# Attention tail with the decode share on chip, index projections one step ahead, first low weights behind the second feature half

## The chip, the core and the metric

The kernel runs on one core of one Trainium2 chip. The metric is device time in microseconds of one execution of the whole program, the median over several. A profile of one execution records every instruction of the five engines (PE is TensorE, DVE is VectorE, ACT is ScalarE, POOL is GpSimd, SP is SyncE, which only issues transfers here) and every DMA packet.

## What is computed

One layer of a streaming encoder, served to a prompt of 1024 frames and to a decode request of 64 frames with a cache of 512. Cut to what matters here:

```python
h = rmsnorm(x) * (1 + scale) + shift            # scale, shift, gate from silu(c) @ w_ada
a_q, a_k, a_v, a_z, i_q, i_k, i_w, b_q, b_k, b_v, b_z, g_a, g_b = split(h @ w_in)
# branch A: score = sum_h relu(i_q . i_k) * i_w ; each query keeps its best k_sel keys
#           attention with QK-norm and a relative bias over the keys that were kept
# branch B: attention over a window of 128 (own chunk and two before), with sinks
o_a = (attn_a * silu(a_z)) @ w_oa ; o_b = (attn_b * silu(b_z)) @ w_ob
y = x + gate * ((sigmoid(g_a) * o_a + sigmoid(g_b) * o_b) @ w_out)
```

Outputs are y of both requests and the keys and values that are kept.

## The kernel before

**Tiles.** Tokens are cut into nine tiles: 0 to 7 are 128 prompt frames each, tile 8 is the 64 decode frames. Every product is made in float32 precision from three matmuls (`three`, L1557): a high half and a low half of each operand, high x high, high x low, low x high. ScalarE makes high halves by a copy, VectorE or GpSimd makes low halves by subtracting the high half from the original. For the features these are HH and HL (`h_low`, L1333), for the weights WH (`w_hi`, L1009) and WL (`w_lo`, L868). The features are made in two halves of the model dimension (f = 0, 1) and in three parts of tokens each (0 to 128, 128 to 512, 512 to the end); `hl_done` counts 4 for each, so 12 after the first half, 20 when the second half lacks only its last part, and 24 at the end.

**Index projections.** `project(i, f)` (L1580) multiplies half f of tile i's features by the index weights, 12 matmuls of 324 columns. Tiles 0 to 3 have PSUM banks 0, 1, 4 and 5; tiles 4 to 8 all use bank 0 (`ibank`, L388). The first halves of tiles 0 to 3 stand between the products of the adaLN weights. Then a loop of steps i = 0 to 13 (L1697) holds, for TensorE: second halves of tiles 0 and 1 in step 0, of 2 in step 1, of 3 in step 2; for i = 4 to 8 both halves of tile i; then the transposes of tile i-1 (IN to IQT and IKT), the four score heads of tile i-1 (from tile 2 on), and woven between the heads the quarters of column piece p = i-4 (`piece`, L1659), which is the next chunk of the big projection. ScalarE's steps (L1096) are: evacuate piece i-5 (`nat_evac`, L1080: one copy, then eight squares that also sum), copy tile i's index projection from PSUM to NIDX (`idx_out`, L1040, counted by `idx_evac`), copy the transposed tile i-1 to IQT and IKT, apply relu to the score heads. VectorE splits NIDX (`idx_high`, L1340) and sums the scores; GpSimd makes the low halves of IN and, in between, the low weights of the next chunk. Its first four of these stand ahead of its loop and wait for the second adaLN transposes (`mod_pe`, L881).

**Attention.** 136 units, one per tile, branch and head (the decode tile's heads go in pairs, units 128 to 135). A step s runs on all engines: TensorE makes unit s's scores, the transposes that are listed for s in `TP` (L447), and every second step the product with V. VectorE adds the bias and finds the extreme, ScalarE takes the exponential, and both copy transposed banks; the table `EV` (L481) deals these copies out in turn. A group g is a tile and a branch; `GEND[g]` is the unit behind its last. Its sums become reciprocals on VectorE (RDEN, step GEND+1), are transposed by TensorE ("R" in TP, GEND+2), copied to RDT, stored to memory by SP (`rdd`, GEND+3) and loaded back spread over the partitions (RB, or RBX for the decode tile, GEND+4). At GEND+4 VectorE multiplies the result by the gate rows ATS (loaded from `gz`), GpSimd multiplies by RB (`ZR_AT`), and SP stores it to `attd` (`OUT_AT`).

**Output projection.** The attention result comes back from `attd` as ZST in three column groups (0 to 384, 384 to 768, and 768 to 1088, whose last 64 columns are the decode tile). ScalarE makes the high halves ZH (`attention_high`, L1167), VectorE the low halves ZL (`attention_low`, L1439). Loads of ZST 0 and 1 and of the first two weights ORAW are issued by ScalarE (`z_load`, L1175; L1203), ZST 2 by SP behind the step loop (L805), when all stores to `attd` have landed. TensorE makes the output tiles in the order of `OPROJ`: (0, 0), (0, 1), (1, 0), (1, 1), (0, 2), (1, 2), then column blocks 2 to 7 with three groups each; the fifth, (0, 2), is the first that reads group 2. GpSimd makes the low weights WOL (`wo_low`, L918), the second of them behind its step loop. The result is gated (GT), split into MH and ML, and multiplied by the last weights.

## Time and profile before

| | us |
|---|---|
| median of three runs | 1015.71 (1014.78 to 1016.16) |
| the profiled execution | 1014.79 |
| its span, first to last instruction | 1013.0 |
| TensorE busy | 953.0 (94%) |
| VectorE busy | 653.4 (65%) |
| ScalarE busy | 393.9 (39%) |
| GpSimd busy | 375.7 (37%) |

How to read it: times in the rows are microseconds from the first instruction of the span. A row of the engine's timeline gives start, duration, engine, source line, operation, what is written and read, the shape, how many were merged, and in brackets how long the engine was idle before it and what it waited for. Lines are those of the kernel before.

### The profile page before, as it was taken

The numbers are of one execution on the slowest core, as the hardware profiler recorded it, in microseconds if no ns is written. First come the engines' busy times: TensorE is split into PE (matmuls) and PEld (weight loads), VectorE is DVE, ScalarE is ACT, GpSimd is POOL, SyncE is SP. The second block draws the span as 40 slices with busy tenths as digits, with TensorE's granted clock in tenths as the row PEclk, the third lists the DMA queues.
The fourth block names the chain that finished last, engine by engine and source line by source line (L and its number), as shares of the span: only waits on it lengthen the run. The fifth ranks groups of instructions, "written<-read, shape, count | busy, mean of one in ns | idle before, by whom it ended". The sixth has DMA issues, their size and how long they took to land.

```text
span 1013.0 us, 17631 instructions
## 1 busy us (share of the span) xinstructions
PE 953.0 (94%) x6468; PEld 851.8 (84%) x6482; DVE 653.4 (65%) x1375; ACT 393.9 (39%) x1166; POOL 375.7 (37%) x420
## 2 busy tenths in 40 slices
PE   3859999999999999999999889999999879999998
PEld 2558887878789999999999767778867769999998
DVE  6563365999999999999980477665665543331111
ACT  5674566444322322122211566666655522212100
POOL 0261123222243533121233488655640325527332
PEclk9989999999999999999999799999999989999999
DMA  9830013643461323232132755433246475534242
GB/s 322 304 78 25 24 46 107 225 154 102 140 202 60 115 82 108 80 108 76 63 136 70 236 147 145 122 92 86 83 129 174 108 232 152 153 98 135 97 124 73
DMA packets 113243, 126.92 MB, mean 125 GB/s; under 512 B 13161, under 2 KB 90361, under 8 KB 113034
## 3 DMA queue, kind: packets, MB, share of 16 engines
q1 hardware_dynamic: 102754, 114.82, 36.5%
q10 hardware_dynamic: 10408, 11.01, 3.5%
q8 instruction: 52, 0.85, 0.4%
q14 instruction: 29, 0.24, 0.1%
HBM read 95.75 MB, written 36.02 MB: 130 GB/s over the span
## 4 chain that ended last, share of the span: by engine, by line
PE 81%; issue 5%; POOL 4%; DVE 3%; ACT 3%; DMA 3%; SPq 1%; ACTq 0%; POOLq 0%; DVEq 0%
PE PS L1559 20%; PE PS L1560 20%; PE PS L1561 20%; PE PS L1801 6%; PE PS L1827 5%; PE PS L1742 4%; PE PS L1656 2%; PE PS L1760 1%; PE PS L1805 1%; POOL YO L1004 1%; PE PS L1620 1%; DMA XN<-in_x_prompt 1%; DMA ZST<-attd 1%; PE PS L1568 1%; DVE HL L1338 1%
## 5 line engine op out<-in xcount | busy, mean ns | idle before, releaser
L1559 PE MATMUL PS<-HH,WH 128*128 128x384 f32 (+1 forms) x576 | 188.8, 328 | 0.0
L1561 PE MATMUL PS<-HH,WL 128*128 128x384 f32 (+1 forms) x576 | 187.9, 326 | 0.0
L1560 PE MATMUL PS<-HL,WH 128*128 128x384 f32 (+1 forms) x576 | 187.7, 326 | 0.0
L1394 DVE MAX8 M<-SC 128x8 f32<-128x384 f32 (+3 forms) x210 | 174.7, 870 | 11.6 <-DVE SC L1399 11.0
L1399 DVE MATCH_REPLACE8 SC<-M,SC 128x384 f32<-128x384 f32 (+3 forms) x210 | 179.9, 863 | 0.0
L876 POOL TENSOR_TENSOR WL<-RAW,WH 128x512 fp32r<-128x512 f32 x72 | 94.2, 1312 | 180.8 <-ACT WH L1023 180.8
L1559 PE MATMUL PS<-WH,HH 128*128 128x512 f32 (+3 forms) x288 | 110.2, 382 | 8.9 <-DVE HL L1338 8.7
L1559 PEld LDWEIGHTS PS<-HH,WH 128*128 128x128 f32 x576 | 108.1, 188 | 3.8 <-issue 3.7
L1560 PE MATMUL PS<-WL,HH 128*128 128x512 f32 (+3 forms) x288 | 108.3, 376 | 0.0
L1561 PE MATMUL PS<-WH,HL 128*128 128x512 f32 (+3 forms) x288 | 108.2, 376 | 0.0
L1560 PEld LDWEIGHTS PS<-HL,WH 128*128 128x128 f32 x576 | 108.1, 188 | 0.0
L1561 PEld LDWEIGHTS PS<-HH,WL 128*128 128x128 f32 x576 | 108.1, 188 | 0.0
L1221 ACT ACTIVATE PB<-PB,NM 128x256 f32<-128x256 f32 (+9 forms) x136 | 86.2, 634 | 25.1 <-DVE NM L1495 24.0
L1150 ACT ACTIVATE STG<-PS 128x384 f32<-128x384 f32 (+1 forms) x48 | 22.8, 475 | 155.1 <-PE PS L1561 155.1
L1559 PE MATMUL PS<-UH,MH 128*128 128x256 f32 (+1 forms) x288 | 81.5, 283 | 0.0
L1560 PE MATMUL PS<-UL,MH 128*128 128x256 f32 (+1 forms) x288 | 81.4, 283 | 0.0
L1561 PE MATMUL PS<-UH,ML 128*128 128x256 f32 (+1 forms) x288 | 81.2, 282 | 0.0
L1559 PE MATMUL PS<-ZH,WOH 128*128 128x384 f32 (+1 forms) x192 | 63.9, 333 | 9.0 <-DVE TM L1538 5.7
L1549 DVE TENSOR_TENSOR YT<-PS,GATE 128x256 f32<-128x256 f32 (+1 forms) x36 | 15.3, 424 | 87.0 <-PE PS L1561 71.2
L1559 PEld LDWEIGHTS PS<-WH,HH 128*128 128x128 f32 (+1 forms) x288 | 53.8, 187 | 20.0 <-POOL WL L876 8.8
L1495 DVE CUSTOM_DVE_ANT_0 PB<-PS,BTA 128x256 f32<-128x256 f32 (+6 forms) x56 | 46.1, 823 | 33.5 <-PE PS L1805 21.9
L1742 PE MATMUL PS<-IDF,PB 128*128 128x128 f32 (+1 forms) x436 | 65.4, 279 | 0.1
(202 smaller groups left out, 1957.0 us busy)
## 6 DMA issues: line engine op xcount, KB each, us to landing
RAW<-in_w_all SPq DMA_DIRECT2D x72, 256.0 KB, 2.7
gz<-STG SPq DMA_DIRECT2D x48, 192.0 KB, 1.8
WADA<-in_w_ada SPq DMA_DIRECT2D x16, 512.0 KB, 11.9
snat<-STG SPq DMA_DIRECT2D x24, 256.0 KB, 2.0
QKV<-snat SPq DMA_DIRECT2D x8, 768.0 KB, 5.8
GT<-gz SPq DMA_DIRECT2D x32, 192.0 KB, 2.5
XN<-in_x_prompt SPq DMA_DIRECT2D x8, 512.0 KB, 6.6
btad<-bvd ACTq DMA_DIRECT2D x4, 1024.0 KB
```

Source lines behind the costliest of these rows:

```text
L876: nc.gpsimd.tensor_tensor(WL[c % 2][:, k, 0:cw], raw, WH[c % 2][:, k, 0:cw].bitcast(F32), ALU.subtract).then_inc(lo_done, 1)
L1150: nc.scalar.activation(STG[:, q % 3, 0:gn], bank(pbank(p))[:, 0:gn], ACT.Sigmoid).then_inc(piece_ev, 1)
L1221: nc.scalar.activation(PB[u % NPB][0:r, 0:nk], PB[u % NPB][0:r, 0:nk], ACT.Exp, scale=-1.0, bias=NM[0:r, br, h:h + 1], accum_out=DEN[0:r, ...
L1394: V.max(M8[0:r, a, :], w).then_inc(sel_step, 1)
L1399: V.match_replace(w, M8[0:r, a, :], w, TAKEN).then_inc(sel_step, 1)
L1495: V.tensor_tensor_reduce(out=PB[u % NPB][0:r, 0:nk], in0=v, in1=bias, scale=1.0, scalar=init, op0=ALU.add, op1=ALU.min, accum_out=NM[0:r, ...
L1559: T.matmul(out, wh, mh, start=first, stop=False)
L1560: T.matmul(out, wh, ml, start=False, stop=False)
L1561: return T.matmul(out, wl, mh, start=False, stop=last)
L1742: last = T.transpose(out[0:m, c:c + r], PB[v % NPB][0:r, 128 * b:128 * b + m], IDF[0:r, 0:r])
L1801: last = T.matmul(out, q, keys[:, kv, part, k0 + b:k0 + b + m], start=(part == 0), stop=(part == 1 and br == 1))
L1827: last = T.matmul(PS[half, 7, 128 * h:128 * h + r], v, PT[PSLOT[u + kv] % 3][0:m, p_col(u + kv, b):p_col(u + kv, b) + r], start=(b == 0), ...
```

## The change

Three edits. First, the index projection of tile 4 gets bank 6 and moves ahead of the loop (first half) and to step 2 (second half); the second halves of tiles 0 to 3 move together into steps 0 and 1; in steps 4 to 7 tile i+1 is projected, and step 8 has no projection. ScalarE copies tile 4 in step 3, behind tile 3; the other tiles' copies stay where they were. Second, GpSimd's first four low weights of the next chunk wait for `hl_done` at 20 in place of `mod_pe`. Third, the decode tile's attention no longer goes through memory: GpSimd writes it straight into ZST 2, whose place in SBUF moves; SP loads the 256 prompt columns of ZST 2 as soon as the store of tile 7 has landed, inside the step loop. With it go step numbers: the reciprocals' transposes, store and load one step later in every group, ScalarE's loads of ZST 1 and ORAW from unit 128 to 130, and the steps of `attention_high(1)`, WOH, `attention_low(1)` and `wo_low(0)`. The slots of ML are renumbered.

```diff
-        ZST = [at(f"ZST{g}", [128, KD, GROUPS[g][1]], F32, (WB, WB + 12288, 122880)[g]) for g in range(3)]
+        ZST = [at(f"ZST{g}", [128, KD, GROUPS[g][1]], F32, (WB, WB + 12288, 98304)[g]) for g in range(3)]
+        MLP = (2, 3, 4, 5, 6, 0, 1, 7)
-            return (0, 1, 4, 5)[i] if i < NAT0 else 0
+            return (0, 1, 4, 5, 6)[i] if i <= NAT0 else 0
-            TP[GEND[g] + 2].append(("R", g, 0))
+            TP[GEND[g] + 3].append(("R", g, 0))
-        RD_AT, RB_AT, FIN_AT = ({GEND[g] + d: g for g in range(2 * NT)} for d in (1, 3, 4))
+        RD_AT, RB_AT, FIN_AT = ({GEND[g] + d: g for g in range(2 * NT)} for d in (1, 4, 4))
...
                 if s in OUT_AT:
                     g = OUT_AT[s]
                     tt, br = g // 2, g % 2
+                    if tt == SAMPLE:
+                        continue
                     sp.wait_ge(zr_done, g + 1)
...
+                    if g == 2 * SAMPLE - 1:
+                        sp.wait_ge(qk_pe, U8)
+                        for i in range(2):
+                            sp.wait_ge(att_out[i], 16 * SAMPLE)
+                        sp.dma_start(ZST[2][:, :, 0:SEQ - GROUPS[2][0]], att_v[:, :, GROUPS[2][0]:SEQ]).then_inc(z_in[2], 16)
...
-            for i in range(2):
-                sp.wait_ge(att_out[i], 16 * NT)
-            g0, gn = GROUPS[2]
-            sp.dma_start(ZST[2][:], att_v[:, :, g0:g0 + gn]).then_inc(z_in[2], 16)
...
-            pool.wait_ge(mod_pe, 2)
+            pool.wait_ge(hl_done, 20)
             for n in range(KD, KD + W_FIRST):
                 w_lo(n)
...
-                if s == U8 + 3:
+                if s == NU - 1:
                     wo_low(0)
...
-                    nc.gpsimd.tensor_tensor(z, z, (RBX if g // 2 == SAMPLE else RB)[:, :, 0:r], ALU.mult).then_inc(zr_done, 1)
+                    if g // 2 == SAMPLE:
+                        pool.wait_ge(qk_pe, U8)
+                        nc.gpsimd.tensor_tensor(ZST[2][:, 4 * (g % 2):4 * (g % 2) + 4, SEQ - GROUPS[2][0]:], z, RBX[:, :, 0:r], ALU.mult).then_inc(zr_done, 1)
+                    else:
+                        nc.gpsimd.tensor_tensor(z, z, RB[:, :, 0:r], ALU.mult).then_inc(zr_done, 1)
...
-                if 1 <= i < NT:
+                if 1 <= i < NT and i != NAT0:
                     idx_out(i)
+                if i == NAT0 - 1:
+                    idx_out(NAT0)
...
                 act.wait_ge(z_in[g], 16)
+                if g == 2:
+                    act.wait_ge(zr_done, 2 * NT)
...
-                if s == U8:
+                if s == U8 + 2:
                     act.wait_ge(qs_lo, NT)
...
-                if s == U8 + 4:
+                if s == U8 + 6:
                     attention_high(1)
-                if s == U8 + 3:
+                if s == U8 + 5:
                     act.wait_ge(oraw_in[0], 16)
...
-                if i >= NAT0:
-                    pe.wait_ge(idx_evac, 1 if i == NAT0 else i)
+                if i == NAT0:
+                    pe.wait_ge(mod_ready, 1)
+                if i > NAT0 and f == 0:
+                    pe.wait_ge(idx_evac, 1 if i == NAT0 + 1 else i)
...
                 project(i, 0)
+            project(NAT0, 0)
...
-                if i == 0:
-                    project(0, 1)
-                if i + 1 < NAT0:
+                for n in {0: (0, 1), 1: (2, 3), 2: (4,)}.get(i, ()):
+                    project(n, 1)
+                if NAT0 <= i < NT - 1:
+                    project(i + 1, 0)
                     project(i + 1, 1)
-                if NAT0 <= i < NT:
-                    project(i, 0)
-                    project(i, 1)
```

ScalarE in steps 3 to 5 of the index loop. NIDX is the copy of an index projection, the row of 128x384 or 128x512 on PS with x4 is the relu of the score heads, STG is the copy of a column piece and the 128x64 rows its squares; brackets name the semaphores waited for. Before:

```order
L1047 ACTIVATE NIDX<-PS 128x324 [waits idx_lo,ik_out1,idx_pe]
L1117 ACTIVATE IQT<-PS 128x4x128 [waits idx_t]
L1124 ACTIVATE IKT<-PS 128x2x128
L1078 ACTIVATE PS<-PS 128x384 [waits score_pe] x4
L1047 ACTIVATE NIDX<-PS 128x324 [waits idx_lo,ik_out0,idx_pe]
L1117 ACTIVATE IQT<-PS 128x4x128 [waits idx_t]
L1124 ACTIVATE IKT<-PS 128x2x128
L1078 ACTIVATE PS<-PS 128x512 [waits score_pe] x4
L1086 ACTIVATE STG_60<-PS 128x512 [waits piece_pe]
L1093 ACTIVATE PS,SSQ<-PS 128x64 [waits nat_copied]
L1093 ACTIVATE PS,SSQ<-PS 128x64 x7
L1047 ACTIVATE NIDX<-PS 128x324 [waits idx_lo,ik_out1,idx_pe]
```

And now:

```order
L1055 ACTIVATE NIDX<-PS 128x324 [waits idx_lo,ik_out1,idx_pe]
L1055 ACTIVATE NIDX<-PS 128x324 [waits idx_lo,ik_out0,idx_pe]
L1127 ACTIVATE IQT<-PS 128x4x128 [waits idx_t]
L1134 ACTIVATE IKT<-PS 128x2x128
L1086 ACTIVATE PS<-PS 128x384 [waits score_pe] x4
L1127 ACTIVATE IQT<-PS 128x4x128 [waits idx_t]
L1134 ACTIVATE IKT<-PS 128x2x128
L1086 ACTIVATE PS<-PS 128x512 [waits score_pe] x4
L1094 ACTIVATE STG_60<-PS 128x512 [waits piece_pe]
L1101 ACTIVATE PS,SSQ<-PS 128x64 [waits nat_copied]
L1101 ACTIVATE PS,SSQ<-PS 128x64 x7
L1055 ACTIVATE NIDX<-PS 128x324 [waits idx_lo,ik_out1,idx_pe]
```

Tile 4's NIDX moved up, ahead of tile 2's IQT; tile 5's, the last row of each, stands where it stood, behind the piece and its squares.

SyncE around the end of the attention steps. attd is the store of a finished group, ATS the gate rows, rdd the reciprocals' store, RBX their load for the decode tile, GT the rows that gate the output tiles. Before:

```order
L779 DMA RBX<-rdd 64x4x64 [waits zr_done,rdd_out0]
L779 DMA RBX<-rdd 64x4x64
L744 DMA GT<-gz 128x384 [waits exp_done]
L744 DMA GT<-gz 128x384
L796 DMA attd<-ATS 128x4x128 [waits zr_done]
L764 DMA ATS<-gz 128x4x64 [waits att_out1]
L770 DMA rdd<-RDT 4x128 [waits tev_dve]
L779 DMA RBX<-rdd 64x4x64 [waits zr_done,rdd_out1]
L779 DMA RBX<-rdd 64x4x64
L796 DMA attd<-ATS 128x4x64 [waits zr_done] x2
L744 DMA GT<-gz 128x384 [waits pv_pe]
L744 DMA GT<-gz 128x384 x3
```

And now:

```order
L745 DMA GT<-gz 128x384 [waits exp_done]
L745 DMA GT<-gz 128x384
L780 DMA RBX<-rdd 64x4x64 [waits zr_done,rdd_out0]
L780 DMA RBX<-rdd 64x4x64
L799 DMA attd<-ATS 128x4x128 [waits zr_done]
L805 DMA ZST_181<-attd 128x8x256 [waits att_out1,att_out0,qk_pe]
L765 DMA ATS<-gz 128x4x64 [waits att_out1]
L771 DMA rdd<-RDT 4x128 [waits tev_dve]
L780 DMA RBX<-rdd 64x4x64 [waits zr_done,rdd_out1]
L780 DMA RBX<-rdd 64x4x64
L745 DMA GT<-gz 128x384 [waits pv_pe]
L745 DMA GT<-gz 128x384 x3
```

The load of ZST 2 moved up from behind the GT loads to right behind tile 7's store, ahead of ATS, the reciprocals' store and RBX of the decode's branch B; the two stores of the decode tile are gone, and the first GT pair passes ahead of the first RBX pair.

## Rows read from the trace of the kernel before

**Rows 1.** The page's chain that ended last, shares by engine

```profile
PE 81%; issue 5%; POOL 4%; DVE 3%; ACT 3%; DMA 3%; SPq 1%; ACTq 0%; POOLq 0%; DVEq 0%
```

**Rows 2.** Timeline of TensorE, front (start, us, engine, line, shape, [idle before])

```profile
59.34 0.46 PE L1559 MATMUL PS<-WH,HH 128*128 128x324 f32 x1 [4.37 <-DVE HL L1338]
...
69.66 0.96 PE L1716 MATMUL PS<-IDR,IN 128*128 128x128 f32 x6 [2.69 <-POOL IN L896]
```

**Rows 3.** Timeline of TensorE, attention and output projection

```profile
586.49 0.27 PE L1746 MATMUL PS<-IDF,RDEN 128*8 128x128 f32 x1 [2.44 <-DVE RDEN L1517]
...
784.56 0.27 PE L1746 MATMUL PS<-IDF,RDEN 128*8 128x128 f32 x1 [1.98 <-DVE RDEN L1517]
...
809.49 0.45 PE L1559 MATMUL PS<-ZH,WOH 128*128 128x384 f32 x1 [1.46 <-POOL WOL L921]
...
823.73 0.64 PE L1559 MATMUL PS<-ZH,WOH 128*128 128x320 f32 x1 [5.65 <-DVE TM L1538]
```

**Rows 4.** Stretches: busy us of PE, PEld, DVE, ACT, POOL; granted clock; DMA

```profile
59.52:62.93 3.41, 3.41 (x14) 3.41 (x14) 3.40 (x8) 1.12 (x3) 2.52 (x4) 0.50 0.68 164
...
69.76:80.00 10.24, 7.05 (x28) 5.96 (x29) 4.19 (x8) 3.98 (x9) 6.17 (x9) 0.50 0.35 85
82.70:128.00 45.30, 45.30 (x246) 39.43 (x245) 16.39 (x30) 23.77 (x79) 5.19 (x12) 1.00 0.06 21
585.00:588.00 3.00, 1.51 (x12) 1.13 (x13) 2.83 (x10) 1.86 (x7) 3.00 (x5) 1.00 0.34 95
...
823.80:827.50 3.70, 3.70 (x14) 3.70 (x15) 1.91 (x3) 0.96 (x2) 2.02 (x2) 0.50 0.68 193
```

**Rows 5.** Timeline of TensorE, step 5: first product, then transposes behind 24 products

```profile
90.30 0.31 PE L1559 MATMUL PS<-WH,HH 128*128 128x324 f32 x1
...
93.88 0.62 PE L1716 MATMUL PS<-IDR,IN 128*128 128x128 f32 x6
```

**Rows 6.** Timeline of ScalarE, step 5: piece copy, last square's sum, index copy

```profile
90.50 0.60 ACT L1086 ACTIVATE STG<-PS 128x512 f32<-128x512 f32 x1 [0.78 <-PE PS L1561]
...
92.67 0.21 ACT L1093 ACTIVATION_READ_ACCUMULATOR PS<-PS 128x1 f32 x1
94.08 0.44 ACT L1047 ACTIVATE NIDX<-PS 128x324 f32<-128x324 f32 x1 [1.20 <-PE PS L1561]
```

**Rows 7.** Timelines of ScalarE, VectorE and GpSimd, second feature half and tile splits

```profile
56.64 0.51 ACT L1068 ACTIVATE HH<-XT 128x384 fp32r<-128x384 f32 x1
...
53.79 0.56 DVE L1338 TENSOR_TENSOR HL<-XT,HH 128x384 fp32r<-128x384 f32 x1 [0.20 <-ACT HH L1068]
54.72 4.48 DVE L1338 TENSOR_TENSOR HL<-XT,HH 128x384 fp32r<-128x384 f32 x3 [0.37 <-ACT HH L1068]
59.12 1.36 DVE L1347 CAST IN<-NIDX 128x256 fp32r<-128x256 f32 x1
...
72.20 1.24 DVE L1348 COPY IW<-NIDX 128x4 f32<-128x4 f32 x1
...
54.42 5.91 POOL L876 TENSOR_TENSOR WL<-RAW,WH 128x512 fp32r<-128x512 f32 x4 [4.01 <-ACT WH L1023]
```

**Rows 8.** Timeline of ScalarE's queue: issue of both ORAW loads

```profile
777.27 4.25 ACTq L1203 DMA_DIRECT2D ORAW<-in_w_o  x2
```

**Rows 9.** Chain that ended last, in order of time: transfers

```profile
797.25 3.11 DMA attd<-ATS
...
809.59 8.35 DMA ZST<-attd
```

**Rows 10.** Transfers issued at 809.5 to 812, then 800.3 to 804: KB, us to landing

```profile
GT<-gz SPq DMA_DIRECT2D x2, 192.0 KB, 7.4
...
ATS<-gz SPq DMA_DIRECT2D x1, 128.0 KB, 2.3
RBX<-rdd SPq DMA_DIRECT2D x2, 64.0 KB, 2.7
```

**Rows 11.** Timeline of GpSimd: second low weights of the output projection

```profile
807.07 2.36 POOL L921 TENSOR_TENSOR WOL<-ORAW,WOH 128x1024 fp32r<-128x1024 f32 x1
```

More of the change, by code:

```diff
@@ L985, in _ @@
                 pool.wait_ge(m_hi, i + 1)
-                nc.gpsimd.tensor_tensor(ML[:, j, g0:g0 + gn], TM[:, i % 2, 2, 0:gn], MH[:, j, g0:g0 + gn].bitcast(F32), ALU.subtract).then_inc(m_lo, 1)
+                nc.gpsimd.tensor_tensor(ML[:, MLP[j], g0:g0 + gn], TM[:, i % 2, 2, 0:gn], MH[:, j, g0:g0 + gn].bitcast(F32), ALU.subtract).then_inc(m_lo, 1)
                 if g == 2 and j + 2 < KD:
@@ L1520, in _ @@
                     attention_low(0)
-                if s == U8 + 6:
+                if s == U8 + 7:
                     attention_low(1)
@@ L1719, in _ @@
                     if j == 2:
-                        pe.wait_ge(idx_evac, NAT0)
+                        pe.wait_ge(idx_evac, NAT0 + 1)
                     if 2 <= j < SAMPLE:
@@ L1855, in _ @@
                 for k in range(KD):
-                    last = three(bank(4 + i % 3)[0:rows_of(tt), 0:YW], MH[:, k, tcols(tt)], ML[:, k, tcols(tt)],
+                    last = three(bank(4 + i % 3)[0:rows_of(tt), 0:YW], MH[:, k, tcols(tt)], ML[:, MLP[k], tcols(tt)],
                                  UH[c][:, k, :], UL[c][:, k, :], k == 0, k == KD - 1)
```

## The prediction

> **What bounds the kernel now.** I read the page's chain of work that ended last first: 81% of it is TensorE [rows 1]. Outside the first 80 us the kernel is a row of matmuls, and the time moves only by what makes TensorE wait or run at 1.2 GHz. So I read next, engine by engine in order of time, where TensorE sits idle. There are three places. At the front it waits 4.37 us for VectorE's low half of the features and 2.69 for GpSimd's low half of tile 1's index projection [rows 2]. In the attention phase two transposes of the reciprocals wait 2.44 and 1.98 us, and in the output projection there are waits of 1.46 and 5.65 us [rows 3]. The view by stretches shows what idling costs besides: behind the 4.37 us, the 2.69 and the 5.65 TensorE worked at 1.2 GHz, behind the 2.44 it kept 2.4 GHz [rows 4]. From 82.7 to 128 us, where index projections, scores and the first column pieces alternate, it is never idle [rows 4]. There the change acts most.
>
> **Part 1: index projections one step ahead.** Before, step i (4 to 8) projects tile i, then transposes tile i-1 and scores it with piece i-4 woven in. Tiles 4 to 8 share bank 0, so each waits for idx_out, the copy of the tile before it. ScalarE makes that copy behind the evacuation of piece i-5. In step 5 its row reads: copy of the piece from 90.50, eight squares with their sums until 92.88, then NIDX [rows 6]. Meanwhile TensorE projects from 90.30 to 93.88 [rows 5]: the 24 products are the cover for ScalarE's 2.4 us.
> The change takes that cover away. Step 5 now begins with tile 6, which needs idx_evac at 6, that is tile 5's NIDX, and on ScalarE piece 0's copy and eight squares still stand ahead of that NIDX. Piece 0 is the last thing TensorE did. So TensorE stands from 90.30 until NIDX has run, 92.88 + 0.44 = 93.32, and some 0.13 to wake: 3.15 us. The same holds before tiles 7 and 8: **3 x 3.15 = +9.5 us**. Queued behind the wait are the transposes, the scores and the next piece, all on the path.
> Step 8 has no projection any more. Before, 3.6 us of products and 0.5 of transposes lay ahead of its piece [rows 5]; now the piece waits for the squares of piece 3, 92.88 - 90.30 + 0.1 = 2.7 us after the end of the last one: 2.7 - 4.1 = **-1.4 us**.
> Clock: 14 products touch the 3.41 us at 1.2 GHz of rows 4, some 0.26 each, against 3.58 / 24 = 0.149 at 2.4; such a drop costs 3.41 - 13 x 0.149 = 1.5 us. A wait of 3.15 lies between the 2.69 behind which the clock was low and the 4.37; only the 2.44 left it high [rows 2, 3, 4]. I take a drop at most of the four waits: **+4 us** (0 to 6).
>
> **Part 2: the front, with GpSimd's four low weights moved.** Tile 4's first half (12 products, 1.8 us) falls into idle time before 59.34: free. One low half of tokens 128 to 512 took 0.56 us alone, and three took 4.48 with GpSimd's weights beside them [rows 7]. Without these the last follows its high half, 57.15 + 0.56 = 57.7, and the second projections start 1.6 us before 59.34. But GpSimd's 5.91 us do not vanish. They now run from 57.8 to about 63.6, on top of VectorE's splitting of tile 0 and of the last part's scaling. The rows show what that does: a VectorE instruction waits for a whole GpSimd instruction, even a copy of 4 columns (1.24 us) [rows 7]. Cast, weights copy and first scale then wait for one w_lo each where before the cast alone did (1.36): 2 x 1.4 less some cover, +1.9 us; +2.7 if the second cast waits too. All that hangs on it moves: ScalarE's high halves, tile 1's copy, hl_done at 24. And tile 4's second half, now ahead of tile 1's transposes, waits for hl_done at 24 and then takes 1.8 us, or 3.1 at 1.2 GHz. Tile 4's NIDX, put before tile 2's IQT copy on ScalarE, waits for tile 2's store. The first score comes 3.8 us later at worst and 0.3 at best (the lock harmless, the slow clock shorter); nearer to rows 7 is **+2.5 us**.
> Rows 7 show instructions that wait in turn for whole instructions. The Trainium skill, SBUF — State Buffer, section "SBUF: two separate sides", states it as a rule that speaks against this edit: VectorE and GpSimd take a shared pair of ports as an exclusive lock for the whole instruction, VectorE whenever it reads two SBUF inputs or runs in a two-port mode. By it the second cast waits as well and the front costs 3.3, not 2.5: weights moved behind one group of instructions only fall on the next.
>
> **Part 3: attention.** The reciprocals' transposes go one step later, behind one more score product. In tile 1 that hides some 0.7 of the 2.44 us. The 1.98 us at 784.56 comes from ScalarE, held 4.25 us by issuing the two loads of ORAW [rows 3, 8]; those issues move from unit 128 to unit 130, in front of the copy of the transposed unit 126, whose bank has to be free for the reciprocal's transposes. Its wait is replaced by one of 2 to 3 us. WOH, its low half and GpSimd's multiplication of tile 7 slide behind the loads. **-0.5 us** in sum (-2 to +1.5).
>
> **Part 4: the decode share on chip.** Before: the last att store, then ZST, 8.35 us [rows 9], then the high and low halves; TensorE waits until 823.73 and runs slow until 827.5, where 14 products in 3.7 us lose some 1.7: 7.3 us. Now the load leaves out the decode columns and goes out when the store of tile 7 has landed. That was 797.25 + 3.11 = 800.36 [rows 9], with the slide of part 3 about 802. One fifth smaller, 8.35 x 0.8 = 6.7 us, it lands near 808 to 809, and the decode halves come from GpSimd. The wait of 5.65 us goes. What is late next? SP's queue holds behind that load the gate rows of the decode's branch B (ATS), the store of its reciprocals, then RBX. Before, ATS took 2.3 us and RBX 2.7 in an empty queue; two GT loads right behind ZST took 7.4 [rows 10]. If so, VectorE's attention_low(3) waits for ATS until then, and the second half of output tile (0, 1) with it; RBX lands near 812, GpSimd multiplies, and only then makes the low weights for which TensorE waited 1.46 us [rows 3]. From load to these weights I count 6.7 (landing) + 3.3 (RBX, the second issued 0.6 later) + 0.9 (256 columns, where 1024 take 2.36, and a wake-up) + 2.4 (the weights) = 13.3 us in that shadow [rows 9 to 11], and some 9.6 outside it, the store taking ATS's 2.3 and its issue 0.7; then two output tiles in 818.08 - 809.49 = 8.6 [rows 3]. Output tile (0, 2) starts between 820.2 and 823.9, at full clock, against 823.73 + 1.7: a gain of 1.5 to 5.2, in the middle **-3.3 us**. The bounds are -7 (the waits for weights shrink too) and 0.
> Rows 10 have small loads land with the large one ahead of them. The Trainium skill, DMA: Bandwidth & Descriptors, section "Queues, rings and completion order", says that rings are consumed in order but that completion is not first in, first out over an issuing engine. By that alone the small store could pass, and the tail would give 5, not 3.3.
> The ML slots' new numbers and wo_low(0)'s new step cost nothing: no instruction of GpSimd changes its place by them.
>
> **Sum.** 9.5 - 1.4 + 4 + 2.5 - 0.5 - 3.3 = **+10.8 us**. The profiled execution took 1014.79 us (span 1013.0), which gives 1025.6. The median lies 0.9 above it, so 1026.5.
>
> **Rivals.** (a) *The tail gives nothing back*: the port and SP's queue both at their worst, +3.8 in place of 2.5 and 0 in place of -3.3: +15.4, 1031 us. For it speak rows 7 and 10, against it that the queue was empty at 800 before. Chance 0.18. (b) *Even*: the clock stays at 2.4 GHz behind waits of 3.15 us, as it did behind 2.44, and the tail wins its 7: 9.5 - 1.4 + 1 - 0.5 - 7 = +1.6, 1017 us. Chance 0.10. (c) *Faster: the front is refilled*. Tile 4 fills it so well that the 10.24 us at 1.2 GHz from 69.76, 7.05 of them busy [rows 4], run at 2.4: worth 3, with 1.6 from the earlier start and 3.6 for tile 4's hidden products, -8 in place of +2.5. With no clock lost later and the tail at -7: 9.5 - 1.4 - 8 - 0.5 - 7 = -7.4, 1008 us. It decides where the port delays tile 0 by less than about 1 us; rows 7 speak against that. Chance 0.08. (d) The forecast, 1021 to 1030: 0.64.
>
> **How the numbers follow.** The waits of part 1 follow from who stands ahead of whom, so the range leaves out (c) and the lower part of (b), and takes in the bounds of clock, port and queue: 1018 to 1032 us. A measurement of this kernel tells about 0.2%, 2 us, from no change. Below 1013.7 lies (c): faster 0.08; within 2 us most of (b): same 0.10; the rest, slower, 0.82.
>
> **What would show it.** Part 1 is right if TensorE has three waits near 3 us before 128x324 products, ended by ScalarE's NIDX and a dozen us apart, with the clock falling behind them; wrong if 80 to 130 us stays without idle time. Part 2: VectorE's casts and scales near 58 to 64 us at 1.3 us each, and a first score after 75 us. Part 4: ZST issued near 801, no wait of 5 us before output tile (0, 2), but ATS, RBX and the weights late. The forecast falls if the tail is worth more than 10 us, or if the evacuation of a piece isn't ahead of NIDX.

## The result and the profile after

| | before, us | after, us |
|---|---|---|
| median | 1015.71 (1014.52 to 1016.16, five runs) | 1031.19 (1025.3 to 1032.33, five runs) |
| the profiled execution | 1014.79 | 1025.3 |
| its span | 1013.0 | 1023.5 |

The ratio is 1.0136, with an interval of 1.0116 to 1.0156: the change makes the kernel slower. The profiled execution came out 0.3 us below the sum (1025.6), and the median 4.7 above the forecast (1026.5), inside the range. What is known of why the two differ is told below.

Where the time went, by how late the changed kernel is at the same piece of work, from the two timelines of TensorE:

| TensorE starts | before | after | late by |
|---|---|---|---|
| the first product behind the features | 38.83 | 37.89 | -0.94 |
| the second feature half's products | 59.34 | 56.99 | -2.35 |
| the second pair of score heads | 76.43 | 77.58 | 1.15 |
| the last scores of the index phase | 168.15 | 181.07 | 12.92 |
| attention, tile 6 | 678.83 | 691.80 | 12.97 |
| end of the span | 1013.0 | 1023.5 | 10.5 |

So nearly 12 us go between 77 and 181 us. The page names the cause in one row of its costliest groups. Columns are busy time, mean ns of one, and behind the last bar the idle time ahead of the group and what ended most of it:

```profile
L1571 PE MATMUL PS<-WH,HH 128*128 128x512 f32 (+3 forms) x288 | 111.7, 388 | 19.5 <-ACT NIDX L1055 8.7
```

Of 19.5 us of idle time, 8.7 ended with ScalarE's NIDX. Before, no wait of TensorE of over 0.3 us ended so. The timeline of TensorE in the changed kernel has them at three places, and one more before piece 4:

```profile
95.50 0.39 PE L1571 MATMUL PS<-WH,HH 128*128 128x324 f32 x1 [2.89 <-ACT NIDX L1055]
112.49 0.38 PE L1571 MATMUL PS<-WH,HH 128*128 128x324 f32 x1 [2.89 <-ACT NIDX L1055]
128.14 0.51 PE L1571 MATMUL PS<-WH,HH 128*64 128x324 f32 x1 [2.89 <-ACT NIDX L1055]
145.28 0.50 PE L1571 MATMUL PS<-WH,HH 128*128 128x512 f32 x1 [2.00 <-ACT PS L1101]
```

The timeline of ScalarE at the first of them says what NIDX stood behind. The rows answer to [rows 6]:

```profile
92.65 0.60 ACT L1094 ACTIVATE STG<-PS 128x512 f32<-128x512 f32 x1 [0.78 <-PE PS L1573]
93.28 0.21 ACT L1101 ACTIVATE PS<-PS 128x64 f32<-128x64 f32 x1
...
94.81 0.21 ACT L1101 ACTIVATION_READ_ACCUMULATOR PS<-PS 128x1 f32 x1
94.87 0.49 ACT L1055 ACTIVATE NIDX<-PS 128x324 f32<-128x324 f32 x1
```

The copy of piece 0 and its eight squares run from 92.65 to about 95.0, while TensorE idles from 92.61; NIDX follows, then the products. Before, the same ScalarE work ran beside 24 products [rows 5, 6].

The view by stretches gives the granted clock behind the four waits (the number before the DMA share: 1.00 is 2.4 GHz, 0.50 is 1.2), first of the changed kernel:

```profile
97.00:100.40 3.40, 3.40 (x15) 3.40 (x14) 0.00 (x0) 0.00 (x0) 0.36 (x2) 0.50 0.00 0
112.60:116.00 3.40, 3.40 (x24) 3.40 (x25) 0.37 (x3) 0.00 (x0) 1.30 (x3) 1.00 0.04 10
127.72:131.12 3.40, 2.98 (x11) 2.54 (x12) 0.50 (x3) 0.28 (x1) 1.29 (x3) 0.50 0.07 14
145.40:148.80 3.40, 3.40 (x15) 2.81 (x16) 0.49 (x3) 1.78 (x4) 1.30 (x3) 1.00 0.04 7
```

It fell behind the first and the third: 15 products in 3.40 us behind the first, and 11 in the 2.98 us of work behind the third, where 24 ran in 3.40 us at 2.4 GHz. Behind the second wait, just as long, it did not fall.

The front is as in the forecast in kind. VectorE's timeline (against [rows 7]; before, the copy took 0.15, the first scale 0.54 and four scales together 1.92) and GpSimd's:

```profile
57.13 1.24 DVE L1359 CAST IN<-NIDX 128x256 fp32r<-128x256 f32 x1 [0.29 <-ACT NIDX L1055]
58.29 1.26 DVE L1360 COPY IW<-NIDX 128x4 f32<-128x4 f32 x1
59.47 0.21 DVE L1361 CAST IN<-NIDX 128x128 fp32r<-128x128 f32 x1
59.60 3.87 DVE L574 TENSOR_SCALAR XT<-XT,SCL,MOD 128x512 f32<-128x512 f32 x4
...
56.93 5.34 POOL L880 TENSOR_TENSOR WL<-RAW,WH 128x512 fp32r<-128x512 f32 x4 [7.43 <-DVE HL L1350]
```

The tail makes up 2.5 us. The wait of 5.65 us ahead of output tile (0, 2) [rows 3] is gone: in the last row below its first product has no idle time before it. SP's queue, then, in the timeline of TensorE, two waits ahead of the load, the one wait of over 2 us behind it, and that product:

```profile
813.29 0.38 SPq L805 DMA_DIRECT2D ZST<-attd  x1
813.72 1.17 SPq L765 DMA_DIRECT2D ATS<-gz  x1
814.93 0.41 SPq L771 DMA_DIRECT2D rdd<-RDT  x1
819.16 1.25 SPq L780 DMA_DIRECT2D RBX<-rdd  x2
...
804.47 1.46 PE L1840 MATMUL PS<-PT,VAS 128*64 128x128 f32 x20 [1.44 <-ACT PT L530]
809.79 0.89 PE L1840 MATMUL PS<-PT,VBS 128*64 128x128 f32 x8 [3.28 <-DVE PT L527]
826.08 0.44 PE L1571 MATMUL PS<-ZH,WOH 128*128 128x384 f32 x1 [2.09 <-POOL WOL L925]
836.10 0.31 PE L1571 MATMUL PS<-ZH,WOH 128*128 128x320 f32 x1
```

The two waits ahead of the load, before the decode tile's products with V, were 0.34 and 0.84 us in the kernel before. 813.29 less the 13.0 us by which the middle of attention is late is 800.3; the forecast had about 802. Behind the load stand the gate rows, the reciprocals' store and RBX, as counted in part 4.

### The profile page after: what moved, and what is told of

It reads as the page before. It is cut to its first block and busy times, and to the rows that moved or that the text cites. A ratio compares the mean times of both kernels' runs of the same rounds, so it can differ in the third digit from the quotient of the medians.

```text
span 1023.5 us, 17645 instructions
## 1 busy us (share of the span) xinstructions
PE 960.2 (94%) x6482; PEld 854.8 (84%) x6482; DVE 649.5 (63%) x1375; ACT 391.5 (38%) x1166; POOL 376.6 (37%) x420
## 5 line engine op out<-in xcount | busy, mean ns | idle before, releaser
L1571 PE MATMUL PS<-WH,HH 128*128 128x512 f32 (+3 forms) x288 | 111.7, 388 | 19.5 <-ACT NIDX L1055 8.7
```

Of the source, the lines that this page charges most:

```text
L1571: T.matmul(out, wh, mh, start=first, stop=False)
```

## The experiments

Theory T: TensorE's loss is the order on ScalarE (NIDX behind a piece and its squares) and the clock behind the waits. Rivals: the moved weights of GpSimd, or the tail. The twelve runs below hold medians of 6 to 12 executions each, in four series (e1 to e4, e5 to e8, e9 to e11, e12). The kernel before gave 1015.3 to 1015.9 beside them; where kernels of two series are close, their ratios to it are what can be compared.

| run | median, us | ratio to before | interval |
|---|---|---|---|
| changed, NIDX first (e1) | 1017.34 | 1.0008 | 0.9991 to 1.0025 |
| before + index edit alone (e2) | 1029.76 | 1.0132 | 1.0103 to 1.0160 |
| before + tail alone (e3) | 1012.77 | 0.9970 | 0.9951 to 0.9990 |
| changed, again (e4) | 1029.89 | 1.0135 | 1.0108 to 1.0163 |
| changed, weights back (e5) | 1027.71 | 1.0121 | 1.0099 to 1.0142 |
| tail alone, loads back (e6) | 1012.31 | 0.9966 | 0.9948 to 0.9984 |
| before + reciprocals alone (e7) | 1020.11 | 1.0038 | 1.0023 to 1.0052 |
| tail + mended index edit (e8) | 1012.91 | 0.9972 | 0.9959 to 0.9985 |
| before + decode share alone (e9) | 1012.08 | 0.9968 | 0.9953 to 0.9982 |
| e9 + mended index edit (e10) | 1012.74 | 0.9971 | 0.9960 to 0.9981 |
| changed, index edit undone (e11) | 1015.80 | 1.0009 | 0.9991 to 1.0027 |
| e9, load of ZST 2 behind RBX (e12) | 1009.08 | 0.9949 | 0.9930 to 0.9969 |

**NIDX ahead of the piece (e1).** In the changed kernel, on ScalarE:

```diff
-                if 0 <= i - 1 - NAT0 < NT:
-                    act.wait_ge(piece_pe, i - NAT0)
-                    nat_evac(1, i - 1 - NAT0, i - 1 - NAT0)
                 if 1 <= i < NT and i != NAT0:
                     idx_out(i)
+                if 0 <= i - 1 - NAT0 < NT:
+                    act.wait_ge(piece_pe, i - NAT0)
+                    nat_evac(1, i - 1 - NAT0, i - 1 - NAT0)
```

> The changed kernel with one thing moved: on ScalarE, NIDX of tile i stands ahead of the copy and the squares of piece i-5 in steps 5 to 8, not behind them. Theory: the three waits of 2.89 us before tiles 6, 7 and 8 come from that order alone. NIDX then runs during the scores, the three waits go (8.7 us) and with them the clock drops behind them (in the profile of the changed kernel two, 3.41 us each at 1.2 GHz, some 1.7 us each): 1025.3 - 8.7 - 3.4 = 1013, between 1011 and 1016. The wait of 2.0 us in step 8, for the squares of piece 3, stays. Rival, the front or the tail is where the time went: no less than 1022.

The ratio fell from 1.0135 to 1.0008. ScalarE's timeline has NIDX before the piece's copy now, during the last products of the piece:

```profile
93.32 0.44 ACT L1055 ACTIVATE NIDX<-PS 128x324 f32<-128x324 f32 x1
94.19 0.60 ACT L1094 ACTIVATE STG<-PS 128x512 f32<-128x512 f32 x1 [0.44 <-PE PS L1573]
```

and in the view by stretches TensorE is busy without a gap, at 2.4 GHz, from 94 to 128 us, where all three places lie now; of the four only the wait before piece 4 is left (its timeline's row):

```profile
94.00:128.00 34.00, 34.00 (x193) 29.38 (x193) 11.15 (x23) 17.91 (x69) 3.88 (x9) 1.00 0.08 27
...
134.71 0.50 PE L1571 MATMUL PS<-WH,HH 128*128 128x512 f32 x1 [2.00 <-ACT PS L1101]
```

One line's place in ScalarE's order is worth 12.6 us of the changed kernel's 14.5, by the medians of one series. The time lies 1.3 us above the expected edge; what is left over has its place in the front (e11) and before piece 4 (e8).

**The index edit alone (e2)**, put into the kernel before: tile 4's bank and place, the projections one step ahead, NIDX of tile 4 in step 3. Its diff is the one ahead of the prediction without GpSimd's wait and the tail.

> The kernel before with the index edit alone: tile 4 in bank 6 and early, the projections one step ahead, NIDX where the change has it. GpSimd's weights and the tail as before. Theory: three waits of 2.9 us before 128x324 products (8.7), two or three clock drops (1.5 to 1.7 each), step 8 gives 1.6 back, the front costs 0 to 2.5: 1015.7 + 10 to 14, so 1026 to 1030. Rival, the moved weights of GpSimd cost most: at most 1020.

1029.76, inside the expected 1026 to 1030. The three waits are 2.89, 2.88 and 2.89 us, the one before piece 4 is 2.00, and the clock fell behind all three:

```profile
93.00:96.40 3.40, 3.40 (x13) 3.40 (x14) 0.49 (x3) 0.00 (x0) 1.28 (x3) 0.50 0.04 10
110.10:113.50 3.40, 3.40 (x13) 3.40 (x14) 0.38 (x3) 0.00 (x0) 1.28 (x3) 0.50 0.05 10
127.20:130.60 3.40, 3.40 (x13) 2.85 (x14) 0.46 (x3) 0.00 (x0) 1.29 (x3) 0.50 0.06 14
```

**The tail alone (e3)**: the changed kernel with the index edit and GpSimd's wait as before.

> The changed kernel with its index edit and the place of GpSimd's first four weights undone, so the kernel before with the reciprocals a step later, the loads of ZST 1 and ORAW at unit 130, the decode share on chip and the early load of ZST 2. Theory: between the attention phase and the end the changed kernel made up 2.4 us in its profile (13.0 behind at 690 us, 10.5 at the end), so 1015.7 - 2.4 = 1013.3, between 1011 and 1015. Rival, the tail gives nothing back and the queue eats it: 1015.7 or above.

1012.77, 2.6 us faster than before, as expected. With e2 and e11 the three edits by themselves about add up: 14.4 + 3.0 - 2.6 = 14.8, against 14.5 for all of them together (e4).

**The changed kernel again (e4)**, for a second trace.

> The changed kernel once more, unchanged, for a second trace. Its five times lay from 1025.3 to 1032.3, those of the kernel before within 1.7 us, and only the trace of the 1025.3 us is there. Theory: the spread is the clock, since behind the third of the three equal waits it fell and behind the second not; a trace of 1030 us or more shows the same three waits of 2.89 us, and some 10 us more at 1.2 GHz. Rival, the spread is in the tail's transfers: the offset against the trace of 1025.3 us opens behind 790 us.

Its trace is of 1027.8 us, 2.5 longer than the first, so less than the 1030 that the expectation spoke of. The same three waits are there, and the clock fell behind each, and behind the 2.00 us too:

```profile
95.30:98.70 3.40, 3.40 (x15) 3.40 (x14) 0.07 (x1) 0.00 (x0) 1.29 (x3) 0.51 0.04 10
112.40:115.80 3.40, 3.40 (x15) 3.40 (x14) 0.00 (x0) 0.00 (x0) 1.29 (x3) 0.50 0.04 10
129.50:132.90 3.40, 3.40 (x15) 2.80 (x14) 0.08 (x1) 0.00 (x0) 1.29 (x3) 0.50 0.07 14
146.50:149.90 3.40, 3.40 (x9) 2.62 (x10) 0.49 (x3) 0.88 (x3) 1.28 (x3) 0.51 0.04 7
```

The lag against the first trace is -0.2 us at the second projections, 0.2 at the scores, 2.7 at the end of the index phase, 3.7 in attention and 2.5 at the end: it opens in the index phase, with two drops more, and not behind 790 us. Where the other executions lost time was not seen, since only two traces are there. But each execution's mean granted clock is known: of the eleven of this kernel the five at 0.970 and over took 1025.3 to 1030.2 us, the six below it 1029.6 to 1034.0. An estimate from that: 0.005 of the mean clock over 1030 us is some 10 us more at half the clock, so some 5 us where TensorE is busy.

**GpSimd's weights back (e5).**

```diff
-            pool.wait_ge(hl_done, 20)
+            pool.wait_ge(mod_pe, 2)
```

> The changed kernel with GpSimd's first four low weights waiting for the second adaLN transposes again, as before. Theory: in the two traces of the changed kernel the second pair of score heads starts 39.7 and 39.9 us after the first product, with the index edit alone 38.7; so the moved weights cost 1.0 to 1.2 us of front, and the time falls by about that against the changed kernel: 1027 to 1030 where that one gives 1029.9. VectorE's three last low halves take some 4.5 us again beside GpSimd, and its scales of 128x512 under 1 us each. Rival, the sum's +2.5 us for the front is all GpSimd's: 2 us or more faster, below 1027.

1027.71, inside the expected 1027 to 1030, against 1029.89 in another series; the intervals overlap, so by itself this run leaves the price open, from nothing to some 5 us. The traces show both halves of it. From the first product to the second projections the changed kernel took 19.1 and 18.9 us, without the moved weights 20.6 (e2, e8); from there to the second pair of scores 20.6 and 21.0 against 18.1 (e2, e8) and 19.3 (e5). Against e2 and e8 that is one and a half earlier, two and a half longer. The trace of this run (e5) does not show it: it took 21.7 us to the second projections, its first twelve products at 1.2 GHz, so 41.0 us in all where the changed kernel took 39.7 and 39.9.

**The index edit undone (e11)** shows the same price without tile 4's products in the way.

> The changed kernel with its index edit undone, and GpSimd's first four weights behind the second feature half as the change has them. Against the tail alone (1012.8) it shows the price of the weights. Theory: the second projections start 1.6 us earlier and the tile splits take 2.5 us longer, VectorE's scales and casts waiting one GpSimd instruction each, so +1 us: 1013 to 1015. Rival, the sum's full price of 1.9 to 2.7 us and more without tile 4's products to cover it: 1015 or more. Rival the other way, the port is harmless and the earlier start is kept: below 1012.

1015.80 against 1012.77 for the tail alone: 3.0 us for the weights, by the ratios 0.4%, with an interval of some 0.1 to 0.7%. The larger price, the rival's, is what came out. In the two traces the first column piece starts 46.4 us behind the first product with the weights moved (e11) and 44.5 without (e3), so 1.9 us of it is seen there; where the rest goes is not.

**ScalarE's loads back to unit 128 (e6)**, in the kernel with the tail alone:

```diff
-                if s == U8 + 2:
+                if s == U8:
                     act.wait_ge(qs_lo, NT)
```

> The kernel with the tail alone, and ScalarE's loads of ZST 1 and ORAW issued at unit 128 again, not 130. Theory: at unit 130 they are in flight when the reciprocals of tile 7's branch B are stored, and that store lands only with them: RB was issued 5.9 us behind the store against 2.6 before, and the load of ZST 2 went out at 806.2, not near 801. With the loads early RB follows the store within 3.5 us, ZST 2 goes out 2 to 5 us earlier, the waits of 1.0 and 2.5 us for the decode tile's products shrink: 1.5 to 4 us less than the tail alone, 1009 to 1011.5. Rival, the transposed reciprocals wait for ScalarE again (1.98 us before) and take it back: 1012 or more.

RB is issued 1.2 us behind the store, where it was 5.9, so what the loads do to the store is seen in the two traces. A gain in time is not: 1012.31 is on the rival's side and can't be told apart from 1012.77. TensorE's wait before the decode tile's products grew from 2.53 to 3.39 us while the one for the weights shrank from 1.72 to 0.61.

**The reciprocals a step later, alone (e7)**, in the kernel before:

```diff
-            TP[GEND[g] + 2].append(("R", g, 0))
+            TP[GEND[g] + 3].append(("R", g, 0))
...
-        RD_AT, RB_AT, FIN_AT = ({GEND[g] + d: g for g in range(2 * NT)} for d in (1, 3, 4))
+        RD_AT, RB_AT, FIN_AT = ({GEND[g] + d: g for g in range(2 * NT)} for d in (1, 4, 4))
```

> The kernel before with the reciprocals a step later and nothing else (their transposes at GEND + 3, store at + 4, load at + 5). Theory: TensorE's waits of 2.44 and 1.98 us for RDEN go or shrink, and little of it is kept, since what follows them waits instead: between -2 and 0 us, so 1013.5 to 1015.5. Rival, this step is where the tail edit's 2.6 us come from: 1013 or less.

A miss of both theories: 4.2 us slower. The waits for RDEN are gone, as expected. But the last load of ZST goes out at 812.77, where it was 809.59 [rows 9], and the stall before output tile (0, 2) is still there in the timeline of TensorE, 3.4 us later than in [rows 3]:

```profile
827.15 0.63 PE L1559 MATMUL PS<-ZH,WOH 128*128 128x320 f32 x1 [5.85 <-DVE TM L1538]
```

The step lengthens the chain reciprocals, store, RBX, att store, ZST, at whose end ZST is issued in the kernel before. But of the load's 3.2 us, 1.8 were there in the middle of attention already (680.62 where the table above has 678.83), with the clock low in more of the front and of attention. So some 1.4 us is the chain's, and the rest of the 4.2 us is not settled by one trace.

**The mended index edit (e8)**: the tail of the change, GpSimd's weights as before, NIDX first as in e1, and piece 4 in the bank that the projections leave:

```diff
-            return (1, 1, 1, 1, 1, 0, 1, 0, 1)[p] if p < NT else (p - 7) % 4
+            return (1, 1, 1, 1, 0, 1, 0, 1, 0)[p] if p < NT else (p - 7) % 4
...
-                    elif p < 6:
-                        pe.wait_ge(piece_ev, p if p < 5 else 4)
-                        if p == 5:
-                            pe.wait_ge(idx_evac, NT)
-                    else:
-                        pe.wait_ge(piece_ev, p - 1 if p < NT else p - 3)
+                    elif p < 4:
+                        pe.wait_ge(piece_ev, p)
+                    elif p == 4:
+                        pe.wait_ge(idx_evac, NT)
+                    else:
+                        pe.wait_ge(piece_ev, p - 1 if p < NT else 9 if p == 11 else p - 3)
```

> The tail of the change, the index edit with NIDX ahead of the piece on ScalarE, GpSimd's weights where they were, and piece 4 in bank 0, which the projections have left by then, in place of bank 1 (pieces 5 to 8 then alternate 1, 0, 1, 0). Theory: the three waits are gone as in the run with the copy first, the 2.0 us before piece 4 go too, and tile 4's products stay in the front, where half of them are free: against the tail alone +1.1 us in the front, -3.6 later, so 1010 to 1012 against 1012.8. Rival, the first row of products only moves idle time about: 1013 or more.

1012.91, the same as the tail alone: between the two ranges, next to the rival's. The four waits are gone, and a new one of 1.30 us for tile 7's IKT stands behind piece 4's first quarter. From the first product to the last scores of the index phase it took 129.7 us, before 129.3: moving tile 4 forward by itself gains nothing.

**The decode share alone (e9)**: of the tail's edits only GpSimd's direct write, the early load of ZST 2 and the place of ML; all steps as before.

> The kernel before with the decode share on chip and the early load of ZST 2 alone: the reciprocals' steps, the loads of ZST 1 and ORAW, and the steps of the high, low and weight halves are those of before. Theory: the early load is all of the tail's gain and the other steps cost; the reciprocals a step later gave +4.2 us by themselves. ZST 2 goes out near 800 us, the wait of 5.65 us before output tile (0, 2) goes, and the decode tile's products wait 0.84 and 0.71 us as before: 1015.8 less 4 to 7, so 1009 to 1012, below the tail with all its steps (1012.8). Rival, the steps are what makes room for the early load, and without them SP's queue or GpSimd holds the weights: 1012.8 or more.

1012.08, just past the slow edge of what was expected. The whole gain of the tail is here: the ratio is 0.9968, that of the tail with all its steps 0.9970. The steps that came with it bring nothing that can be measured here. ZST went out at 799.73; the wait for the weights was 1.80 us.

**The same with the mended index edit (e10).**

> The same tail with the index edit in its mended form (NIDX ahead of the piece, piece 4 in bank 0, GpSimd's weights where they were). Theory: the mended index edit is even, since tile 4's 24 products in the front are paid at 1.2 GHz: within 1.5 us of the decode share alone. Rival, it gains what it lets the front hold (3.6 us of products): 2 us or more faster than that.

1012.74: even, as expected.

**The load behind RBX (e12).** In e9 the 1 MB load stood ahead of three small transfers that GpSimd's low weights wait for. Now, in the branch that loads RBX:

```diff
+                    if g == 2 * NT - 1:
+                        sp.wait_ge(qk_pe, U8)
+                        for i in range(2):
+                            sp.wait_ge(att_out[i], 16 * SAMPLE)
+                        sp.dma_start(ZST[2][:, :, 0:SEQ - GROUPS[2][0]], att_v[:, :, GROUPS[2][0]:SEQ]).then_inc(z_in[2], 16)
...
-                    if g == 2 * SAMPLE - 1:
-                        sp.wait_ge(qk_pe, U8)
...
```

> The kernel with the decode share alone, and SP's load of ZST 2 one place further back: behind the load of RBX of the decode tile's branch B, no longer ahead of the gate rows, the store of the reciprocals and RBX. Theory: these small transfers land only with the 1 MB ahead of them (ATS 5.4 us against 2.3 in an empty queue, RBX 5.5 us behind the store), and the second low weights wait for them: 1.8 us of TensorE. With the load behind them the weights are ready some 3 us earlier and that wait goes, while ZST 2 still lands near 811 us, some 7 us before output tile (0, 2): 1012.1 - 1.8, so 1009 to 1011. Rival, the weights wait for something else, or ZST 2 is late next: 1012 or more.

1009.08, 0.5% below the kernel before and the lowest median of all; the interval still overlaps that of e9, so a gain over e9 is likely and not shown. The DMA view of e9 (KB and us to landing), then that of e12:

```profile
ZST<-attd SPq DMA_DIRECT2D x1, 1024.0 KB, 5.4
ATS<-gz SPq DMA_DIRECT2D x1, 128.0 KB, 5.4
```

```profile
ATS<-gz SPq DMA_DIRECT2D x1, 128.0 KB, 2.3
RBX<-rdd SPq DMA_DIRECT2D x2, 64.0 KB, 2.6
```

TensorE's wait for the weights fell from 1.80 to 1.13 us, and the clock, which in e9's trace was low for 6.8 us behind 797, stayed up there (it was low for 3.4 us at 786 instead). ZST 2 came late by 0.79 us for output tile (0, 2). The difference, 3.0 us between the medians of two series, is more than the wait explains; the rest was not taken apart.

## Why the prediction was right, and where it was off

**Part 1, three waits: right.** Forecast 3 x 3.15, measured 3 x 2.89 = 8.7 us, at the three places, ended by NIDX, and gone when NIDX stood elsewhere (e1). Of the 0.26 us too many, 0.16 lie in counting from the start of the next product, 90.30: the last product of the piece ends only just ahead of ScalarE's copy (92.61 and 92.65 here). The rest is in NIDX, which the sum let begin behind the end of the last square's sum: copy and squares took 2.4 us here too, but NIDX began 0.15 us ahead of their end (94.87 against 94.81 + 0.21).

**Step 8: right.** Piece 4 waited 2.00 us in place of 3.58 us of products: -1.6, forecast -1.4. The forecast left out that this wait can be followed by a lower clock too, as it was in e1 and e4.

**The clock: right in price, undersized for the median.** Forecast 4 us, a drop behind most of four waits at 1.5 each. In the profiled execution the clock fell behind two of four, in e4 behind all four, in e2 behind all three of the equal ones. By the start of the transposes behind each wait, set against the wait without a drop, the two drops cost 1.6 and 1.3 us, e4's four 1.5 to 1.6 each. The two traces of the same kernel differ by 2.5 us, and the two drops more in the index phase are where it opens. The sum met the profiled execution, the shortest of five, and not the median: "the median lies 0.9 above" was carried over from a kernel without such waits. In that series the kernel before spread over 1.6 us and the changed one over 7. In the later ones the kernels spread over 2 to 10 us, the kernel before too (1010.7 to 1020.5), so scatter as such is not the change's; that the clock is what makes its median lie above its first profile rests on the two traces and on the clocks of the eleven executions (e4). That the sum came within 0.3 us of the first profile is partly luck: the clock (2.9 us for the 4) and the waits took less than forecast and the tail gave less back, and the first product came 0.94 us earlier for no reason in the change (it lay between 37.3 and 40.0 us over all traces).

**Part 2, the front: right in kind, the weights alone undersized.** Counted from the first product, the first score came 2.5 us later, as forecast (75.78 less 37.89 is 37.89, before 74.24 less 38.83 is 35.41). The second projections came 1.4 us earlier, forecast 1.6. By itself the move of the weights cost 3.0 us (e11). The instructions that wait were not quite the ones named: cast, copy and first scale did, but so did the scale behind it, while the second cast took 0.21 us in its place. Copy and four scales went from 0.15 + 1.92 to 1.26 + 3.87 us. VectorE shows whole instructions of GpSimd in its times (1.24, 1.26, and 1.51 for the first scale, against 1.34 a weight). The rule of the Trainium skill, SBUF — State Buffer, section "SBUF: two separate sides", that the shared ports are locked for a whole instruction, fits these rows; by it I had the second cast wait as well, and the trace shows that it did not. The conclusion drawn with it, that weights moved behind one group of instructions fall on the next, held.

**Part 3, attention: about right, for another reason.** Forecast -0.5; the lag was 12.92 us ahead of attention and 12.97 in its middle. The wait of 2.44 us [rows 3] went, and nothing was kept. In the view by stretches, before, after and in e9, granted clock as above:

```profile
564.00:600.00 36.00, 29.49 (x225) 23.92 (x225) 24.45 (x86) 20.70 (x74) 25.11 (x33) 0.81 0.75 222
```

```profile
564.00:600.00 36.00, 31.75 (x193) 27.05 (x191) 15.15 (x61) 15.47 (x53) 16.84 (x21) 0.72 0.66 201
```

```profile
564.00:600.00 36.00, 32.11 (x223) 26.04 (x225) 22.21 (x88) 20.52 (x74) 26.32 (x34) 0.72 0.71 216
```

The granted clock near there was lower, low for 20.5 us in one piece where it was 13.7 before (the stretch isn't the same work, the second being 13 us late). Neither need be the step's doing: e9 and e12 keep the reciprocals' old step and have the lower clock too (0.72), and at the place of the 2.44 us wait e9 has none and e12 0.82 us. At the end of attention the 1.98 us at 784.56 went as well, and the lag fell from 12.7 us (792.57 against 779.88) to 10.9 at the first of the decode tile's products with V (804.47 against 793.61). The wait of 3.28 us then took it to 13.3 (809.79 against 796.49). That is the 2 to 3 us that the forecast put in its place; in ScalarE's timeline the copy that ends the 1.44 us wait stands behind WOH, which waited 1.40 us for the moved load of ORAW. The step's price on the chain behind it (e7) was not in the forecast at all. In the changed kernel no price is seen, as the decode share has left that chain: the tail with this step (e3) and without it (e9) differ by 0.7 us, within the spread.

**Part 4, the tail: right in kind, a third too large.** Forecast -3.3, or -3.8 with part 3; measured, both together, -2.5 in the profile and -2.6 alone (e3). Output tile (0, 2) started at 836.10, 823.1 less the 13.0, near the slow end of the forecast's 820.2 to 823.9. The load went out at 800.3 after taking off the lag, and from its issue to the low weights it took 826.02 - 813.29 = 12.7 us, forecast 13.3, by the very chain: ATS landed 5.7 us after its issue, RBX was issued at 819.16 when ZST had landed, GpSimd multiplied at 822.98, and TensorE waited 2.09 us. The rule of the Trainium skill, DMA: Bandwidth & Descriptors, section "Queues, rings and completion order", would have let the small store pass; here RBX, which waits for that store, was issued 4.2 us behind it, when the load ahead had landed (813.29 + 5.7), and e12, with the load behind, shows the other side: RBX 1.96 us behind the store.

**The rivals.** The median is near the 1031 of rival (a), but not by its mechanism: the tail did give back its 2.6 us. Nor did (b) or (c) occur. (b) wanted a clock that stays high and a tail worth 7 us; the clock fell behind ten of twelve such waits (four traces), and the tail gave 2.6. For (c) the front was not refilled for nothing, and the mended index edit (e8, e10) shows why. Tile 4's 24 products leave the steps behind, 3.6 us, but 1.1 us is paid for them ahead of the scores, 1.3 in the new wait for IKT, and the rest went as TensorE worked at 1.2 GHz longer behind the scores.

**What is open.** Why the changed kernel's median lies above its first profile rests on two traces and the mean clocks. e7's 4.2 us, e11's 3.0 and e12's 3.0 are larger than what their traces explain.

## What to carry to other kernels

A step moved ahead on one engine needs its evacuation moved ahead on the engine that empties its bank: look at what stands in front of that copy, and at what covered it before. When a big load is made early, ask which small transfers of the same queue are now behind it; here the kernel with the load behind the last of them had the lowest median (e12), though not clear of the one with the load ahead (e9). A sum made against one profiled execution forecasts such an execution: where it adds waits like those behind which the clock has been seen to fall, the median wants a drop behind each.

## What the runs showed of the hardware

The same wait, 2.89 us before the same products, was followed by a granted clock of 1.2 GHz in ten of twelve cases (after, e2, e4, e5), and the wait of 2.00 us before piece 4 in two of five (e1 and e4; not after, e2, e5). In the rows behind a drop at the 2.89 us waits TensorE made 13 to 15 products of 324 columns in 3.40 us of work, and 11 in 2.98, where 24 ran in 3.40 at 2.4 GHz.

Beside GpSimd's weights of 1.3 us each, float32 between SBUF tiles, four of VectorE's five instructions took about one weight each, whatever their size: 1.24 us for 256 columns, 1.26 for 4, 1.51 for 512 and 1.28 for 64. The fifth, a cast of 128 columns between them, took 0.21.
